# A hybrid decoder layer on eight cores: order of the branch-result blocks, gate loads by halves, order of the first output tiles, and the normalization of the last chunk

### What is the reference?

```python
ya = chunked_sgu(ua, va, ln_v_g, ln_v_b, w_s, b_s) * silu(za)
yb = short_gated_conv(xb, cb, bb, conv_w, conv_b) * silu(zb)
merged = (sigmoid(ga + bias_a) * (ya @ w_oa)
          + sigmoid(gb + bias_b) * (yb @ w_ob))      # gates g_s, merged mg_s
out = merged @ w_out                                  # 2048 x 2048 per core
x = layer_norm(2 ** 0.25 * x + out, ln_g, ln_b)       # ln_g, ln_b per column
```

### What does the change do?

Block 1 of the y blocks is loaded third rather than fourth on the way of a side; with the order (0, 3, 1, 5, 4, 6) all of the first four go out before the gates of quad 129. The gates are loaded in two halves of 512 KB rather than four tiles of 256 KB, each after both of the merged tiles that free its place. The first sixteen output tiles go column block by column block (chunks 0 to 3 with n = 0, then n = 1, ...) rather than in pairs of column blocks, and so the four chunks close at tiles 12 to 15; their scale, shift and gain are taken from a list in order, one step for each tile. The reloads of merged slabs are issued at other places of the SyncE queue. The last chunk is finished on VectorE alone: (x - mean) * gain and then times 1/std plus shift, eight operations of 128x512, where ScalarE did the normalization and VectorE two operations for each block.

```diff
--- before.py
+++ after.py
@@ -91,7 +91,7 @@
 
 
 
-DG = [(c, n) for p in range(2) for c in range(4) for n in (2 * p, 2 * p + 1)]
+DG = [(c, n) for n in range(4) for c in range(4)]
 DG += [(c, n) for c in range(4, NCH) for n in range(4)]
 NXY = 6
 
@@ -254,7 +254,7 @@
     s_cv = nc.alloc_semaphore("s_cv")
     s_gs = [nc.alloc_semaphore("s_gs%d" % i) for i in range(2)]
     s_yb = [[nc.alloc_semaphore("s_yb%d_%d" % (s, b)) for b in range(7)] for s in range(2)]
-    s_og = [[[nc.alloc_semaphore("s_og%d_%d_%d" % (b, r, k)) for k in range(4)] for r in range(2)] for b in range(2)]
+    s_og = [[[nc.alloc_semaphore("s_og%d_%d_%d" % (b, r, k)) for k in range(2)] for r in range(2)] for b in range(2)]
     s_mg = nc.alloc_semaphore("s_mg")
     s_ms = [[nc.alloc_semaphore("s_ms%d_%d" % (r, t)) for t in range(2)] for r in range(2)]
     s_wo = [nc.alloc_semaphore("s_wo%d" % i) for i in range(4)]
@@ -269,6 +269,7 @@
     s_rc = nc.alloc_semaphore("s_rc")
     s_nm = nc.alloc_semaphore("s_nm")
     s_lg = nc.alloc_semaphore("s_lg")
+    s_lm = nc.alloc_semaphore("s_lm")
     s_lz = nc.alloc_semaphore("s_lz")
     s_lb = nc.alloc_semaphore("s_lb")
     s_out = [nc.alloc_semaphore("s_out%d" % i) for i in range(NXY)]
@@ -529,10 +530,11 @@
             if c >= 6:
                 e.wait_ge(s_rc, 2 * (c - 6) + 1)
             e.activation(out=STAT[:, so + 28:so + 29], in_=STAT[:, so + 25:so + 26], func=AF.Sqrt, bias=EPS_AP).then_inc(s_sd, 1)
+            if c == NCH - 1:
+                break
             e.wait_ge(s_rc, 2 * c + 2)
-            for blk in [XY[c % NXY]] if c < NCH - 1 else last_blocks():
-                e.activation(out=blk, in_=blk, func=AF.Identity, bias=STAT[:, so + 31:so + 32],
-                             scale=STAT[:, so + 30:so + 31]).then_inc(s_nm, 1)
+            e.activation(out=XY[c % NXY], in_=XY[c % NXY], func=AF.Identity, bias=STAT[:, so + 31:so + 32],
+                         scale=STAT[:, so + 30:so + 31]).then_inc(s_nm, 1)
         for n in (1, 3):
             e.wait_ge(s_lz, n + 1)
             e.dma_start(out=out_d[(NCH - 1) * 128:, n * 512:(n + 1) * 512], in_=last_blocks()[n]).then_inc(s_out[(NCH - 1) % NXY], 16)
@@ -875,7 +877,7 @@
                 elif k == 3:
                     c11(q)
                 e.wait_ge(s_st, 6 * q + 3 + k)
-                e.wait_ge(s_og[b][r][k], 16 * (u + 1))
+                e.wait_ge(s_og[b][r][k // 2], 16 * (u + 1))
                 og = OG[b][r][:, 2 * c + t, :]
                 e.tensor_tensor(out=og, in0=og, in1=bank(q, k), op=ALU.mult).then_inc(s_con, 1)
 
@@ -905,22 +907,35 @@
             if c >= 6 and n == 0:
                 e.wait_ge(s_nm, c - 5)
             e.bn_stats(out=STAT[:, so + n * 6:so + (n + 1) * 6], in_=blk).then_inc(s_bn, 1)
-            if closed and n in (0, 2) and closed[-1][1] == 0:
-                scale_shift(closed[-1][0])
-                closed[-1][1] = 1
-            elif closed and n in (1, 3) and closed[-1][1] == 1:
-                gain(closed[-1][0])
-                closed[-1][1] = 2
+            if closed and closed[0][1] == 0:
+                scale_shift(closed[0][0])
+                closed[0][1] = 1
+            elif closed:
+                gain(closed.pop(0)[0])
             if n == 3:
                 e.wait_ge(s_bn, dg + 1)
                 e.bn_aggr(out=STAT[:, so + 24:so + 26], in_=STAT[:, so:so + 24]).then_inc(s_ag, 1)
                 closed.append([c, 0])
-        scale_shift(NCH - 1)
+
+        so = d_base(NCH - 1)
+
+        def centre(n):
+            blk = last_blocks()[n]
+            e.scalar_tensor_tensor(out=blk, in0=blk, scalar=STAT[:, so + 24:so + 25], in1=LNG[:, n * 512:(n + 1) * 512],
+                                   op0=ALU.subtract, op1=ALU.mult).then_inc(s_lm, 1)
+
+        e.wait_ge(s_ag, NCH)
+        centre(0)
+        e.wait_ge(s_sd, NCH)
+        e.reciprocal(out=STAT[:, so + 30:so + 31], in_=STAT[:, so + 28:so + 29]).then_inc(s_rc, 1)
+        centre(1)
+        e.wait_ge(s_rc, 2 * NCH - 1)
         for n, blk in enumerate(last_blocks()):
-            e.wait_ge(s_nm, NCH + n)
-            e.tensor_tensor(out=blk, in0=blk, in1=LNG[:, n * 512:(n + 1) * 512], op=ALU.mult).then_inc(s_lg, 1)
-            e.wait_ge(s_lg, NCH + n)
-            e.tensor_tensor(out=blk, in0=blk, in1=LNB[:, n * 512:(n + 1) * 512], op=ALU.add).then_inc(s_lz, 1)
+            e.wait_ge(s_lm, n + 1)
+            e.scalar_tensor_tensor(out=blk, in0=blk, scalar=STAT[:, so + 30:so + 31], in1=LNB[:, n * 512:(n + 1) * 512],
+                                   op0=ALU.mult, op1=ALU.add).then_inc(s_lz, 1)
+            if n < 2:
+                centre(n + 2)
 
 
     def run_pool(e):
@@ -1046,7 +1061,7 @@
         def gate_at(w, ee, tp): return q_g(2 * ee + w, tp) - 96
 
 
-        Y_ORDER = ((0, 1), (3, 2), (5, 4), (1, 6), (4, 5), (6, 7))
+        Y_ORDER = ((0, 1), (3, 2), (1, 6), (5, 4), (4, 5), (6, 7))
 
         def load_y(br, tp, q, at):
             b, used = Y_ORDER[at]
@@ -1056,10 +1071,10 @@
 
         def load_og(b, r, k, u):
             tp, pr = divmod(u, 4)
-            c, t = TILES[k]
             i = gate_at(b, 2 * pr + r, tp)
             e.wait_ge(s_gs[i % 2], 16 * (i // 2 + 1))
-            e.dma_start(out=OG[b][r][:, 2 * c + t], in_=g_d[i][:, 2 * c + t]).then_inc(s_og[b][r][k], 16)
+            c = 1 - k
+            e.dma_start(out=OG[b][r][:, 2 * c:2 * c + 2], in_=g_d[i][:, 2 * c:2 * c + 2]).then_inc(s_og[b][r][k], 16)
 
         def load_xy(c):
             e.dma_start(out=XY[c % NXY], in_=xtok_d[c * 128:(c + 1) * 128, :]).then_inc(s_xy[c % NXY], 16)
@@ -1080,26 +1095,25 @@
             e.dma_start(out=g_d[i], in_=GT[i % 2]).then_inc(s_gs[i % 2], 16)
             if q == 112:
                 e.wait_ge(s_ys, 16 * 32)
-                for k in range(4):
+                for k in range(2):
                     load_og(0, 0, k, 0)
 
             if 123 <= q < 127:
                 for at in ((0, 1), (2, 3), (4,), (5,))[q - 123]:
                     load_y(0, 0, 124, at)
             if q == 126:
-                for at in range(3):
+                for at in range(4):
                     load_y(1, 0, 127, at)
         e.wait_ge(s_q, 7 * 128)
-        for k in range(4):
+        for k in range(2):
             load_og(0, 1, k, 0)
-        load_y(1, 0, 127, 3)
         e.wait_ge(s_gs[0], 16 * 16)
-        for k in range(4):
+        for k in range(2):
             load_og(1, 0, k, 0)
         load_y(1, 0, 127, 4)
         load_y(1, 0, 127, 5)
         e.wait_ge(s_gs[1], 16 * 16)
-        for k in range(4):
+        for k in range(2):
             load_og(1, 1, k, 0)
         for u in range(8):
             if u == 3:
@@ -1116,8 +1130,8 @@
                 load_xy(2)
                 break
             for r in range(2):
-                for k in range(4):
-                    e.wait_ge(s_mg, 4 * (2 * u + r) + k + 1)
+                for k in range(2):
+                    e.wait_ge(s_mg, 4 * (2 * u + r) + 2 * k + 2)
                     load_og(0, r, k, u + 1)
                 if u == 3 and r == 0:
                     load_y(1, 1, 143, 0)
@@ -1149,9 +1163,9 @@
             if c + NXY < NCH:
                 e.wait_ge(s_out[c % NXY], 16 * (c // NXY + 1))
                 load_xy(c + NXY)
-            if c in (4, 8):
-                tb = c // 4 + 1
-                e.wait_ge(s_d, 4 * c)
+            if c in (1, 6):
+                tb = 2 + c // 4
+                e.wait_ge(s_d, 16 * (tb - 1))
                 e.dma_start(out=MGS[tb % 2], in_=mg_d[tb]).then_inc(s_ml[tb % 2], 16)
         for n in (0, 2):
             e.wait_ge(s_lz, n + 1)
```

### What does the profiler show before the change?

How to read it: one execution, slowest core, us unless ns; L and a number is a source line. 1 busy time by engine, 2 the same in 40 slices (tenths; PEclk the granted TensorE clock), 3 DMA queues, 4 the chain that set the end, 5 groups by cost and what they waited for, 6 DMA issues and landing times.

```text
span 2484.6 us, 38615 instructions; the slowest of 8 cores (2469.9 to 2484.6 us)
## 1 busy us (share of the span) xinstructions
PE 2423.3 (98%) x12804; PEld 1209.2 (49%) x12804; DVE 1672.6 (67%) x2721; ACT 503.5 (20%) x781; POOL 343.0 (14%) x313
## 2 busy tenths in 40 slices
PE   5999999999999999999999999999998999999998
PEld 4889644444444444444444444444443444444443
DVE  2588766666676876877767764444457888884755
ACT  1122233333312122121121122222220000000212
POOL 2111121222100000000000000000002232221432
PEclk9999999999999999999999999999999999999999
DMA  9744545434446465556543144555487599578652
GB/s 159 144 106 105 136 115 137 123 106 128 106 71 126 88 108 103 105 93 117 82 97 76 35 111 119 146 132 147 138 278 245 174 308 306 180 223 284 232 192 85
DMA packets 98255, 358.04 MB, mean 144 GB/s; under 512 B 8464, under 2 KB 41360, under 8 KB 68752
## 3 DMA queue, kind: packets, MB, share of 16 engines
q0 software_dynamic: 19920, 151.01, 31.8%
q1 hardware_dynamic: 69152, 195.65, 23.2%
q10 hardware_dynamic: 8992, 8.92, 1.0%
HBM read 363.94 MB, written 125.83 MB: 197 GB/s over the span
## 4 chain that ended last, share of the span: by engine, by line
PE 90%; DMA 7%; DVE 1%; issue 1%; SPq 0%; POOL 0%; ACT 0%; DVEq 0%; ACTq 0%; POOLq 0%
PE ps L294 74%; PE ps L421 9%; PE ps L311 7%; DMA arena<-y_s 2%; DMA mx_s<-arena 2%; DMA arena<-xT 1%; DMA arena<-wf_s 1%; PE ps L332 1%; PE ps L325 0%; SPq L1062 0%; DVE arena L614 0%; DVE arena L668 0%; POOL arena L1005 0%; DVE arena L921 0%; DVE arena L679 0%
## 5 line engine op out<-in xcount | busy, mean ns | idle before, releaser
L294 PE MATMUL ps<-arena 128*128 128x512 bf16 x8960 | 1941.2, 379 | 15.7 <-DVE arena L640 9.9
L294 PEld LDWEIGHTS ps<-arena 128*128 128x128 bf16 x8960 | 875.6, 98 | 1073.0 <-issue 23.9
L564 DVE TENSOR_TENSOR arena<-arena 128x1024 bf16<-128x1024 bf16 x480 | 335.4, 742 | 1.6 <-DMA arena<-wo_s 1.6
L311 PE MATMUL ps<-arena 128*128 128x256 bf16 x2048 | 233.7, 277 | 25.7 <-DMA arena<-xT 25.2
L311 PEld LDWEIGHTS ps<-arena 128*128 128x128 bf16 x2048 | 203.0, 100 | 53.4 <-issue 27.0
L421 PE MATMUL ps<-arena 128*128 128x512 bf16 x1024 | 224.1, 382 | 3.9 <-DMA arena<-wf_s 3.9
L431 ACT ACTIVATE arena<-ps 128x512 f32<-128x512 f32 x160 | 95.6, 597 | 593.6 <-PE ps L294 593.4
L576 DVE TENSOR_TENSOR arena<-ps,arena 128x512 f32<-128x512 f32 x160 | 109.7, 686 | 126.1 <-PE ps L294 125.9
L931 POOL DMA_DIRECT2D arena<-w_q x64 | 34.8, 544 | 1146.7 <-PE ps L294 1135.3
L581 DVE TENSOR_TENSOR arena<-arena,ps 128x512 f32<-128x512 f32 x160 | 110.1, 688 | 97.3 <-PE ps L294 85.7
L586 DVE TENSOR_TENSOR ps<-arena,ps 128x512 f32<-128x512 f32 x160 | 111.3, 696 | 89.9 <-PE ps L294 84.3
(11 more groups left out here) (62 smaller groups left out, 1012.6 us busy)
## 6 DMA issues: line engine op xcount, KB each, us to landing
arena<-w_q POOLq DMA_DIRECT2D x64, 1024.0 KB, 10.9
g_s<-arena SPq DMA_DIRECT2D x32, 1024.0 KB, 6.7
arena<-g_s SPq DMA_DIRECT2D x128, 256.0 KB, 9.1
arena<-wo_s POOLq DMA_DIRECT2D x32, 1024.0 KB, 9.2
y_s<-arena SPq DMA_DIRECT2D x32, 768.0 KB, 5.8
arena<-y_s SPq DMA_DIRECT2D x24, 1024.0 KB, 15.4
mx_s<-arena SPq DMA_DIRECT2D x64, 256.0 KB, 4.2
arena<-mx_s SPq DMA_DIRECT2D x16, 1024.0 KB, 7.0
```

Source lines behind the costliest of these rows:

```text
L294: m = e.matmul(out, lhs[:, k], rhs[:, k], start=(k == 0 and not more), stop=(k == 7), skip_group_check=more)
L311: m = e.matmul(ps[:, n % 4, 0:256], xk[:, c // 2, k // 2, (c % 2) * 128:(c % 2 + 1) * 128], wv[:, k, :], start=(k == 0), stop=(k == KC - 1))
L564: e.tensor_tensor(out=SUMF[sums_of(w)][:, k], in0=plainf(w, ai, aj), in1=plainf(w, bi, bj), op=op).then_inc(s_ws, 1)
```

### How fast was the old version?

| what | before |
|---|---|
| time, median of 3 runs | 2489.02 us (2488.65 to 2498.94) |
| profiled execution | 2486.53 us; span of its slowest core 2484.6 us |
| TensorE busy | 2423.3 us (98%) |
| VectorE busy | 1672.6 us (67%) |
| ScalarE, GpSimd busy | 503.5 us, 343.0 us |
| DMA share of its 16 engines, 1840 to 1860 and 1860 to 1880 us | 1.00 and 0.96 |
| DMA share, 2060 to 2080 us | 1.00 |
| DMA share, 2240 to 2260 and 2260 to 2280 us | 0.98 and 1.01 |
| loads of 1 MB of xtok, 2150 to 2300 us, issue to landing | median 26.8 us (6 loads) |
| loads of 2 MB of wf_s, 2150 to 2300 us, issue to landing | median 23.6 us (4 loads) |

### What was expected?

TensorE, 98% busy, was taken to bound the kernel; its idle gaps and the chain behind the last matmul could give back time. 2 + 2.8 + 3.9 + 1.5 = 10.2 us, so 2489.0 - 10.2 = 2478.8 us, range 2472 to 2486 us.

### What happened to the run time?

About level: a run takes 0.42% less time than it did.

The changed kernel takes 2481.11 us (median of 8 runs, lowest 2477.27) against 2491.52 us before. The ratio is 0.9958 with a 95% interval of 0.9943 to 0.9974, so 10 us (6 to 14 us) are gone. Some executions, of the kernel before too, took 2529 us and more at a lower clock of one or both dies; all ratios here leave them out, while the medians hold them.

The account below looks back on a forecast made before the run.

Parts of the forecast that it names:

- the two terms of the branch projections (2 + 2.8 us): TensorE's waits at branch B's first quad, 2 of 9.33 us back, and at its first quad for later tokens, 2.8 us.
- the terms of the output stage and of the last chunk: Second output tile's wait for output weights gone, 3.9 us; shorter stretch from last statistics to last operation, 1.5 us.
- its 6.4 us: Last chunk: last statistics operation, eight of 0.69 us and a reciprocal, without block gaps, about 6.4 us against 7.92 us.
- the first wait: TensorE at branch B's first quad: 6.36 us for the sum needing block 1, to close with block 1 some 8 us earlier.
- the second: TensorE at branch B's first quad: 2.97 us for block 4, to take over most of the 6.36 us gap before it.
- block 4 could not be passed: Branch B's first quad: block 4 stays behind the same bytes on busy DMA engines, and TensorE can't pass it.
- block 1 goes out earlier, so the sum is earlier: Branch B's first quad: block 1 issued some 8 us earlier should close the 6.36 us gap before the sum.
- the whole of this wait was the block's: Branch B's first quad, second 1024 tokens: block 1 landing about 3 us sooner closes the 2.83 us wait, giving 2.8 us.
- The prediction's strongest way to a loss: Output stage: early residual rows for chunks 1 to 3 free PSUM banks too late, costing some 15 us, 2494 us.

### Why was the prediction right, and where it was not?

The prediction was 2478.8 us, 10.2 us faster; measured were 2481.1 us and 10.4 us. The total is right in part by luck: the two terms of the branch projections (2 + 2.8 us) did not come, and the terms of the output stage and of the last chunk were too small by 3.0 and 0.6 us on the cores that set the time. The two mechanisms that were to pay for 5.4 of the 10.2 us, the order of the output tiles and the last chunk without gaps, are shown.

The main cause is the order of the first output tiles. Before, the second tile wanted the second 2 MB of output weights and waited 3.9 to 4.1 us for them on the four slowest cores. With the new order that load still landed 7.0 us after the stage began on the slowest core, but the first four tiles, 13.8 us, don't need it. The order alone made the kernel 0.25% faster (6 us), and with it the output stage took 221.18 us on all 8 cores instead of 222.5 to 228.2 us. The prediction named this wait and priced it at its idle time, 3.9 us. That was the step mis-sized: the granted clock fell to 0.68 and 0.64 in the two windows of 5 us behind the wait, and the stage lost 6.9 us on the slowest core, 3.9 of waiting and 2.9 of slow clock.

The last chunk was priced at 1.5 us; the stretch from its statistics to the end fell from 7.9 to 5.8 us, 2.1 us. The operations that the prediction named, 0.26 us, eight of 0.69 us and a reciprocal of 0.16 us, add up to 5.9 us and not to its 6.4 us, so its own rows gave 2.0 us. The mechanism, no gaps between blocks, was as predicted; the step between two operations turned out 0.66 us, under their duration of 0.74 us, since each starts before the last has ended.

The first quad of branch B was to get 2 of its 9.3 us of waiting back. The prediction said that the first wait should close, that the second should take most of it, and that block 4 could not be passed. The last held: block 4 went out 6.1 us earlier and landed 0.2 us later, with the DMA engines busy at 0.99 of their time from 1840 to 1883 us. But the first wait did not close. Block 1 was in time (it landed at 1859.75 us, 15 us before the sum); the sum that uses it stood in VectorE's order behind the gate multiplies of the quad before, and these now waited 7.7 us for gates that queue behind four y blocks rather than three. The failed step is "block 1 goes out earlier, so the sum is earlier"; it overlooked what else the engine that makes the sum has to wait for. With the sum moved ahead of those multiplies TensorE waited 9.8 us for block 4 on the slowest core instead. With the gate loads cut to a sixty-fourth, block 4 landed 8 to 10 us sooner and was never waited for, but the gates still landed 22.5 us after issue and TensorE waited 6.0 us for the sum in the mean. So two things hold this quad for nearly the same time, and taking away either gave nothing (0.9957 and 0.9955 of the time before, where the whole change has 0.9958); what both together would give was not run. With the y blocks and gate halves alone the time was within its interval of no change (0.9989, 0.9977 to 1.0001) and the two waits came to 6.8 us in the mean, where kernels with the old loads had 7.2 to 7.7.

The first quad of branch B for the second 1024 tokens was to lose its wait of 2.8 us. It went from 2.2 to 1.7 us in the mean of the cores. Before, six cores waited only 2.0 to 2.1 us there, and on two of them whose VectorE was followed (cores 0 and 5) the sum began right as VectorE ended the quad ahead, with no wait for the block; only the 0.8 us above that, on two cores, can be the block's. And on seven of the eight cores TensorE now waits 0.4 to 1.2 us at later quads for VectorE's first step on their results, which stands behind the sums of weights; in the profile before no core did so after this quad, though some did with the output order or the last chunk alone. The step that failed is that the whole of this wait was the block's.

The prediction's strongest way to a loss, PSUM banks that come free too late because the first four tiles need the residual rows of four chunks, was seen in part: VectorE stood 15.1 us waiting for residual rows in the output stage. TensorE waited for none of it; eight banks are an estimated 27.6 us (8 tiles at 3.45 us) of slack.

The two last stretches of the slowest cores explain 9.0 us of the 10.4 us. What the rest is stays open; the interval of 6 to 14 us holds both.

### What carries over to other kernels?

Read the price of a wait of TensorE from the whole stage on the core that has it against one without, not from the idle time: here the slow clock behind waits of 4 us cost a further 1.5 to 3.0 us. Where a load can't land sooner, order the work so that what comes first does without it. When several loads for one stage share saturated DMA engines, putting one ahead moves the wait to whatever came to stand behind; here only fewer bytes ahead of the last block brought that block in sooner, and even this gave no time while a second wait ended as late. Before crediting an earlier load, look at what else the engine that consumes it does first, and for which loads that waits.

### What did the runs show of the hardware?

In the run with cut gate loads, a load of a sixty-fourth of the bytes took 22.5 us to land when it was issued behind y blocks and a store of 1 MB each, where gate halves of 512 KB have a median of 11.0 us over the whole changed kernel. Gate loads in halves of 512 KB rather than tiles of 256 KB cut the packets of the queue from 69152 to 59936, and its share of the DMA engines did not fall (23.2% and 23.9%): rows of 4 KB rather than 2 KB saved nothing that is seen here. Eight cores of dense bf16 matmuls ran at a mean granted clock of 0.994 to 0.995 in the changed kernel's profile.
